# When ScalarE rounds the next chunk's weights in a convolved, split-precision projection

### What is the reference?

```python
(qkv_raw, z_a, beta_raw, alpha_raw, q_raw, ...) = _split_in(h @ p['w_in'])
def _short_conv(u, buf, w_conv):
    full = jnp.concatenate([buf, u], axis=1)
    out = full[:, 0:T] * w_conv[0]
    for i in range(1, CONV_W):
        out = out + full[:, i:i + T] * w_conv[i]
    return jax.nn.silu(out), full[:, -(CONV_W - 1):]
...
decay = jnp.exp(jnp.where(tri_incl, gcum[..., :, None] - gcum[..., None, :], -jnp.inf))
L = jnp.where(tri_strict, jnp.einsum('bnhid,bnhjd->bnhij', kb, kc) * decay, 0.0)
```

### What was edited?

On ScalarE the copy to the high part moves one chunk earlier in the program. In the slot of chunk u it used to make the high part of chunk u+1, then the Silu of chunk u-1; now it makes the Silu of chunk u-1 and then the high part of chunk u+2 (the slot of chunk 0 also makes that of chunk 1). The copy's waits are the same as before: its raw weights have landed, and the chunk that used its buffer is done. The jobs listed after chunk u, the decay exponential among them, now stand behind that copy. The other engines' programs are unchanged.

```diff
     def act_C(act, u):
-        if u + 1 < 2 * H:
-            act_hi(act, u + 1)
+        if u == 0:
+            act_hi(act, 1)
         if u:
             act_silu(act, u - 1)
+        if u + 2 < 2 * H:
+            act_hi(act, u + 2)
```

### Where does the old version spend its time?

How to read it: one execution, slowest core, us unless ns; L and a number is a source line. 1 busy time by engine, 2 the same in 40 slices (tenths; PEclk the granted TensorE clock), 3 DMA queues, 4 the chain that set the end, 5 groups by cost and what they waited for, 6 DMA issues and landing times.

```text
span 823.5 us, 14091 instructions; the slowest of 8 cores (811.0 to 823.5 us)
## 1 busy us (share of the span) xinstructions
PE 737.5 (90%) x5531; PEld 625.5 (76%) x5531; DVE 442.3 (54%) x1032; ACT 264.6 (32%) x439; POOL 117.4 (14%) x117
## 2 busy tenths in 40 slices
PE   3399899999899799898847899999899989899998
PEld 0168898887778688898847799999677767366998
DVE  0715777556788786888001113654788633455221
ACT  4335335312352532103101224334644522434100
POOL 0155122211232211031000000000111111000000
PEclk9879999999999999989975899999999999999999
DMA  8991222323145344957874445113440041400295
GB/s 255 278 290 51 76 76 86 81 50 79 51 79 124 84 95 92 275 176 201 240 148 129 104 104 103 52 53 120 159 147 27 26 142 64 133 2 0 58 262 172
DMA packets 121522, 97.65 MB, mean 119 GB/s; under 512 B 37696, under 2 KB 113728, under 8 KB 121072
## 3 DMA queue, kind: packets, MB, share of 16 engines
q1 hardware_dynamic: 118768, 87.21, 39.0%
q0 software_dynamic: 2688, 9.54, 4.0%
HBM read 88.65 MB, written 8.08 MB: 117 GB/s over the span
## 4 chain that ended last, share of the span: by engine, by line
PE 60%; DVE 16%; DMA 8%; issue 5%; SPq 4%; DVEq 3%; ACT 3%; POOL 0%; ACTq 0%
PE PS L753 11%; PE PS L776 10%; PE PS L955 6%; PE PS L1093 6%; PE PS L740 3%; DVE region L1491 3%; DMA region<-in_w_in 3%; DVE region L1482 2%; PE PS L724 2%; DVE region L1620 2%; PE PS L896 2%; PE PS L892 2%; DMA region<-in_w_ada 2%; DVEq L1626 2%; PE PS L1056 2%
## 5 line engine op out<-in xcount | busy, mean ns | idle before, releaser
L753 PE MATMUL PS<-region,region 128*128 128x512 f32 x768 | 178.2, 392 | 9.7 <-DVE region L1482 9.7
L753 PEld LDWEIGHTS PS<-region,region 128*128 128x128 f32 x768 | 143.1, 188 | 42.1 <-DVE region L1482 10.9
L776 PE MATMUL PS<-Hq,region 128*128 128x148 f32 (+1 forms) x832 | 121.4, 308 | 12.4 <-DMA region<-in_w_in 7.7
L776 PEld LDWEIGHTS PS<-Hq,region 128*128 128x128 f32 x832 | 116.3, 205 | 14.3 <-DMA region<-in_w_in 8.6
L955 PE MATMUL PS<-region,region 128*128 128x512 f32 x384 | 94.4, 401 | 7.2 <-POOL region L1938 3.6
L955 PEld LDWEIGHTS PS<-region,region 128*128 128x128 f32 x384 | 71.7, 191 | 26.2 <-issue 5.2
L1491 DVE SCALAR_TENSOR_TENSOR region<-PS,tab,region 128x148 f32<-128x148 f32 (+3 forms) x72 | 70.5, 979 | 5.5 <-issue 0.2
L1938 POOL TENSOR_TENSOR region<-region,region 128x512 fp32r<-128x512 f32 x16 | 22.0, 1376 | 224.5 <-ACT region L1355 224.5
L1093 PE MATMUL PS<-region,region 128*128 128x148 f32 x384 | 48.9, 290 | 0.0
L1093 PEld LDWEIGHTS PS<-region,region 128*128 128x128 f32 x384 | 48.5, 190 | 0.0
L1482 DVE TENSOR_TENSOR region<-region,region 128x1024 fp32r<-128x1024 f32 x16 | 26.4, 1651 | 17.6 <-ACT region L1163 17.3
(11 more groups left out here) (302 smaller groups left out, 1105.8 us busy)
## 6 DMA issues: line engine op xcount, KB each, us to landing
region<-in_w_in SPq DMA_DIRECT2D x20, 1024.0 KB, 8.4
region<-in_w_in SPq DMA_DIRECT2D x24, 512.0 KB, 5.2
region<-in_w_ada SPq DMA_DIRECT2D x16, 512.0 KB, 10.3
region<-in_x SPq DMA_DIRECT2D x8, 512.0 KB, 10.9
region<-scratch_gcum POOLq DMA_DIRECT2D x8, 512.0 KB, 6.0
region<-in_w_ada SPq DMA_DIRECT2D x4, 1024.0 KB, 5.3
region<-scratch_latT SPq DMA_DIRECT2D x16, 256.0 KB, 3.1
region<-in_w_o_dn SPq DMA_DIRECT2D x4, 1024.0 KB, 6.5
```

Source lines behind the costliest of these rows:

```text
L753: last = pe.matmul(PS[:, 2 * (u % 2) + b], w[u % 2][:, k], x[:, k, 512 * b:512 * b + 512], start=(k == 0 and first), stop=(k == KD - 1 and ...
L776: x = pe.matmul(PS[:, n % 4, 0:HQ - lo], w[:, k, P * half:P * half + P], Hq[:, k, lo:HQ], start=(k == 0), stop=(k == KD - 1))
```

### How fast was the old version?

| | |
|---|---|
| measured, three runs | median 829.14 us (822.56 to 832.58) |
| profiled execution | 825.28 us; span of its slowest core 823.5 us, fastest 811.0 us |
| busy share of the span | PE 90%, PE weight loads 76%, DVE 54%, ACT 32%, POOL 14% |
| L753, the chunks' matmuls (16 chunks x 48) | 178.2 us busy, 9.7 us idle before, released by DVE L1482 |
| L1482, the low part (16) | 26.4 us busy, mean 1651 ns; 17.3 us idle before, released by ACT L1163 |
| L1491, convolution taps (72) | 70.5 us busy |
| chain that ended last | PE 60%, DVE 16%, DMA 8%, issue 5% |

### Faster or slower?

New time over old: 0.9853, so faster.

| | before | changed |
|---|---|---|
| median of all runs | 824.95 us (6 runs, 820.72 to 832.58) | 816.14 us (6 runs, 809.70 to 832.91) |
| ratio | | 0.9853, 95% interval 0.9808 to 0.9898 |
| the changed kernel once more, beside 11 new runs of before | median 824.3 us | median 812.92 us, ratio 0.984, interval 0.9789 to 0.989 |

In some executions the cores of a die ran at a lower granted clock, among them three of the six of the changed kernel (819.03 to 832.91 us) with its first profiled one; the ratios leave these out, and the profile after shown here is that of the repeated run, where no die was disturbed.

What follows compares the result with a forecast made beforehand. VectorE's loop was taken to bound the second half of the chunks, TensorE after the change; removing nearly all of TensorE's 9.1 us, 8 to 9 us off 829.14 us, gave 820.8 us, range 814 to 828 us.

Steps and rivals of the forecast that it cites:

- the mechanism: Second half of the chunks: VectorE's loop sets the pace, idling 2.08 us behind ScalarE's exponential and copy, 16.6 us over eight chunks.
- TensorE's loss: Between 200 and 330 us TensorE loses 9.1 us over six chunks waiting for the low part; nearly all should go.
- TensorE's floor: Chunk loop: 11.22 us of chunk plus 1.95 us of key products, 13.17 us a period, becomes the limit after the change.
- some 9 us: ScalarE's exponential comes no later, its input being ready only some 9 us after the chunk that used the copy's buffer.
- VectorE's new period: Chunk loop: without the wait VectorE needs about 13.57 - 2.08 = 11.5 us a period, less than TensorE's 13.17 us.
- The other side: Weight-loading stages behind wait for transfers or get a lower clock: about 833 us; slower by over 2% given chance 0.03.

### Why the prediction had the mechanism and missed the size

**The mechanism held, and it is the main cause.** The prediction said that from chunk 7 on VectorE's loop, not TensorE, sets the pace, because ScalarE copies the next high part only after the decay exponential, and that the change takes this wait away. The gain comes from this: the copy no longer stands behind the exponential. VectorE idled 2.08 us before each of eight low parts (16.6 us) and no longer does; from chunk 7 to the first query matmul the kernel went from 126.2 to 115.6 us. The shorter low part described below comes with the same reordering. A further pass of ScalarE ahead of the exponential lengthened that stretch by 20.6 us in the old order and by nothing in the new one (115.6 us). With the change made for chunks 8 to 15 alone it also took 115.6 us.

**The term that was mis-sized is TensorE's loss: the prediction had "8 to 9 us off", from 9.1 us of idle time in the waits; the stretch gave 10.6 us.** Idle time before a matmul is not all that a stall costs. In a steady period the profile of before shows 0.6 us of idle time, but the starts of the chunks went from 13.57 to 12.68 us apart, 0.89 us:

```profile
287.30 11.17 PE L753 MATMUL PS<-region,region 128*128 128x512 f32 x48 [0.59 <-DVE region L1482]
298.31 1.95 PE L816 MATMUL PS<-region 128*128 128x128 f32 x16
300.87 11.18 PE L753 MATMUL PS<-region,region 128*128 128x512 f32 x48 [0.61 <-DVE region L1482]
```

Six stalls make up the 9.1 us; the periods that hold them became shorter by 0.1 to 0.3 us more than the idle time shown, 1.5 us in all, and that brings it to 10.6 us. The prediction also took TensorE's floor as 11.22 + 1.95 = 13.17 us for a period; it is 12.68 us, as the chain of the changed kernel shows:

```profile
265.55 10.89 PE PS L753 x48
276.44 1.78 PE PS L816 x16
278.23 10.89 PE PS L753 x48
289.12 1.78 PE PS L816 x16
290.91 10.89 PE PS L753 x48
301.81 1.78 PE PS L816 x16
303.59 10.89 PE PS L753 x48
```

The spans of two adjoining groups of matmuls overlap in the timeline, and adding them counted some 0.5 us twice. Had the floor been 13.17 us, a period could have lost only 0.40 us. One more reading was off, without effect on the time: the exponential's input was said to be ready "some 9 us" after the chunk that frees the buffer, and the timeline of before gives 12.0 us (226.16 to 238.16 us). In the changed kernel a copy ended at 225.50 us and the exponential behind it began at 232.34 us, so the copy delayed nothing.

**A second cause was not seen: contention on the low part.** The prediction put VectorE's new period at 13.57 - 2.08 = 11.5 us and kept the low part at 2.08 us. It took that long because GpSimd ran beside it, weighing the decay tile whose exponential had just ended; apart from GpSimd it takes 1.22 us, and VectorE's own work in a period is then 13.57 - 2.08 - 0.86 = 10.63 us, an estimate. The two causes overlap rather than add. To reach TensorE's 12.68 us a steady period needed 0.89 us less, and the contention alone nearly gives that: with GpSimd's weighting held back, and ScalarE in the old order, the stretch fell from 126.2 to 120.0 us (ratio 0.9942), although VectorE still waited 16.6 us for the copy. The other half was not run: no kernel took the wait away and left GpSimd's weighting beside the low part. By the estimate 13.57 - 2.08 = 11.49 us it would do for a steady period, so the 10.6 us can't be split between the two. The two periods in which VectorE also has the inverse square roots of the key norms, those of chunks 7 and 11, needed more than the contention gave. The first of them took 15.87 us; it became 15.00 us without the contention, 14.06 us when the copy stood in front of the exponential but still waited for the differences, and 12.84 us when it was early too.

The Trainium skill, GPSIMD Engine Reference, section "1. Specifications", says that GpSimd's interface to SBUF is shared with VectorE and that the two contend when a VectorE instruction has two inputs in SBUF. The low part is such an instruction, and the trace agrees: 2.08 us beside GpSimd's 1.89 us, 1.22 us alone, and 1.23 us where nothing but GpSimd's start was changed. The Trainium skill, ScalarE activation tables: per-element evaluation and per-set limits, section "What a function is on this engine", gives 1283 ns for a table load; the trace has 1.28 us for each, before and after.

**The other side did not come.** The prediction named as its strongest risk that the stages behind would meet their weights earlier, or run at a lower clock, and take the gain back. From the first query matmul to the join of the inverses the median core takes 92.3 us with the change and 94.6 us before, and from there to the end 397.5 and 397.7 us: these medians show nothing given back. The granted clock between the first query matmul and the join has a median of about 0.95 over the cores in both.

**The level.** The prediction of 820.8 us, range 814 to 828 us, started from 829.14 us, the median of three runs that spread over 10 us. Six runs put the kernel before at 824.95 us, 4.2 us lower, and the changed one at 816.14 us, inside the range; but three of the changed kernel's six runs took 809.70 to 813.26 us, and the repeated changed kernel came at 812.92 us, all below it. The gain in the measured ratio, 12.1 us, is half as much again as the 8.3 us between 829.14 and 820.8 us, and its interval (8.4 to 15.8 us) contains the 10.6 us that the trace shows. That the remaining 1.5 us belong to the change was not shown and stays open; the time is that of the slowest core, and between the first query matmul and the join the cores of one execution differ by up to 13 us.

### What carries over to other kernels?

When an engine makes something for a later stage, look at what stands before it in its own program and at what that waits for. Here a copy whose buffer was free at about 226.2 us ran at 239.16 us, because it was queued behind an exponential whose input came last. To size such a change, compare the distance between starts with the one that the next limiting engine shows in an undisturbed period; here the idle rows understated a stall (0.6 us for 0.89 us), and the spans of adjoining groups overlapped. Where an instruction of VectorE takes longer at one place than at another with the same shape, look at what GpSimd does at that moment: holding it back by one wait gave 6.2 us here, where the reordering gave 10.6 us.

### What did the runs show that was not expected?

- The low part (128 x 1024, both inputs in SBUF) took 2.08 us while GpSimd's 1.89 us weighting overlapped it by 1.0 us, and 1.22 us without; GpSimd's own instruction took 1.89 us in both. VectorE lost 0.86 us of the 1.0 us of overlap.
- Holding GpSimd back by a wait made the kernel faster: 0.9942 of the time of before.
- An added ScalarE pass of 1.06 us cost 2.40 us a period, because the following table load of 1.28 us lost its place in the idle time ahead of it.
- A stall of TensorE that the rows show as 0.6 us had moved the next chunk's start by 0.89 us.
